# Experts 1 to 14: third matrix in 512 columns, the next expert's first matrix around the second, two of twelve weight rests on GpSimd

## The chip, the core and the metric

The kernel runs on one core of a Trainium2 chip. The metric is device time in microseconds (us), the median of several executions. The engines are named as in the profile: PE is TensorE, with its weight loads as PEld; ACT is ScalarE, DVE is VectorE, POOL is GpSimd, SP is SyncE, which issues most DMAs.

## What is computed

A small network runs from end to end: two layers of a mixer with a mixture of experts behind each, and then a second block. The change lies in the mixture of experts, which runs once in each of the two layers, over 512 tokens in layer 0 and 256 in layer 1:

```python
for e in range(N_EXPERTS):                       # 16 experts
    hid = jax.nn.silu(tok @ w1[e]) * (tok @ w3[e])   # w1, w3: 1024 x 512
    out = out + gate[:, e:e + 1] * (hid @ w2[e])     # w2: 512 x 1024
```

Only two gates of a token are not zero. So the kernel gathers for each expert the rows of its own tokens, at most 128, and runs the three matrices over those.

## The kernel before

All weights stream from DRAM, in the order of `w_all`, through a ring of three slots of 2 MB (`ring`, 128 partitions by 4096 numbers). An expert has three blocks, its first, third and second matrix (w1, w3, w2), one in each slot. SP loads a slot as soon as the four quarters of the block before in that slot have been used up (line 647).

Float32 products are made from two rounded parts. ACT rounds a quarter of a block (128x1024) into `w_hi` (the high part, line 1673), DVE subtracts it from the ring and writes the rest into `w_lo` (line 2343, called a rest below). Both are single buffers of four quarters, so quarter q of the next block may be written when PE has used quarter q of this one. The rest of the last quarter of a block also tells SP that the slot is free (`split_signal`). PE then makes three products for each piece: high by high, low by high, high by rest (lines 913 and 767).

`turn` (line 932) is the order of one expert on PE, and ACT (1696) and DVE (2361) have their own `turn`. On PE an expert is:

1. w1 in four quarters of 6 matmuls of 512 columns (`quarter`, line 908), which ends in `f_u1`.
2. w3 in two halves of 256 columns, 4 quarters of 12 matmuls of 256 columns. Each half ends in `f_u3`, so DVE can multiply the first half by the gate (`gate_half`, line 2352) while PE makes the second.
3. Transposes of the hidden values (`turn_hidden`, line 929), two for each half, and the eight transposes of the next expert's rows (`turn_rows`, line 922).
4. w2, four quarters of 6 matmuls of 512 columns (line 767), which ends in `f_d`. ACT then copies the result into `ey` (line 1718), waits for that copy, and issues its store to `y_d` (line 1720).

ACT also rounds the copied rows (`copy_rows`, line 1657, with DVE's half at 2336), applies Silu (line 1699) and rounds the hidden values (`hidden_hi`, line 1678, with DVE's `hidden_lo` at 2357). Experts 2 to 13 run in a loop of two experts, and the first and the last two are written out. POOL only gathers rows (line 677) and, at the end of the layer, the expert results (lines 683 and 687): first the lower row of each token, then, when the store of expert 14 has landed, the upper one. Expert 15 stays on the chip. DVE adds both up (line 2425) and PE turns the sum back (line 998), with spare matmuls ahead of it (`warm`, line 740).

The order on each engine is written out by hand, and semaphores join the engines. Before expert 0, DVE writes one-hot tables of the tokens' places (`hot`, line 2282), which PE needs for the token lists.

Of the kernel before, what the change touches and what calls it, by code (L numbers as in the profile page):

```python
# [179 lines left out]
def build(nc, w_all, h0, smalls, rpb, cst_d, ca_d, cb_d, cc_d, sel_d, toep_d, xtok_d, y_d, out_d):  # L180
    ctx = ExitStack()
    with ctx:
# [243 lines left out]

        DW_MIX, DW_MO, DW_RET, DW_RETO, DW_Z, DW_LAST = 4, 24, 32, 80, 96, 96 + 96
# [237 lines left out]
        def _(pool):  # L665
            def gather(layer):
# [4 lines left out]
                for e in range(1, EXPERTS):  # L671
                    if e == 2:
                        pool.wait_ge(ix_rdy, 2 * layer + 2)
                    if e >= 2:

                        pool.wait_ge(f_x, EXPERTS * layer + e - 1)
# [45 lines left out]
        def _(pe):  # L722
# [74 lines left out]
            def router(layer):  # L797
# [51 lines left out]
                for k in range(KT):  # L849
                    last = chain(ps[:, k // 4, (k % 4) * P:(k % 4 + 1) * P],  # L850
                                 [(xtok[:, t, k * P:(k + 1) * P], first_slots[:, t]) for t in tts])
                last.then_inc(f_x, 1)
# [23 lines left out]
            def routed(layer):  # L876
# [4 lines left out]
                c = EXPERTS * layer  # L881
                base = B_MOE0 if layer == 0 else B_MOE1
# [25 lines left out]
                def quarter(e, j, n, q, to, ks, cols, first, final, done=None):  # L908
# [6 lines left out]
                    last.then_inc(split_used if done is None else done, 1)  # L915

                def turn_rows(e, j, half_e):
                    pe.wait_ge(xg_ld[layer][j], half_e * 16 + 16 * j)
                    pe.wait_ge(f_xa, e + c)
# [12 lines left out]
                def turn(e, j, first, last_e, half_e):  # L932
                    some = not (first and j == 0)
                    pe.wait_ge(f_xa, e + (c + 1))
                    pe.wait_ge(f_xd, e + (c + 1))
                    if some:

                        pe.wait_ge(f_s, e + c)
                    if first and j == 1:
                        pe.wait_ge(ix_rdy, 2 * layer + 2)  # L940
                        if layer == 0:
                            mod_cols_of(15, 7, after=9)
                    for q in range(4):
                        quarter(e, j, 0, q, ps[:, 2, :], (2 * q, 2 * q + 1), 512, q == 0, q == 3, f_u1 if q == 3 else None)
                    if some:

                        pe.wait_ge(f_h, e * 2 + 2 * c)
                    for q in range(4):
# [3 lines left out]
                                f_u3 if q % 2 else None)  # L952
                        if q == 2:

                            pe.wait_ge(f_h, e * 2 + (2 * c + 1))
                            if some:

                                pe.wait_ge(f_he, e * 2 + 2 * c)
                            turn_hidden(j, 0)
                    if not last_e:  # L960
                        turn_rows(e + 1, 1 - j, half_e + j)
                    if first and j == 0:
# [6 lines left out]
                    if some:  # L969

                        pe.wait_ge(f_ya, e + c)
                    for k in range(4):
                        if k == 2:
                            pe.wait_ge(f_he, e * 2 + (2 * c + 2))
                        quarter_wait(e, 2, k)
                        for n in range(2):
                            cols = slice(n * 512, (n + 1) * 512)
                            last = three_terms(ps[:, 5 + n, :], ehT_hi[:, k], ehT_lo[:, k], w_hi[:, k, cols], w_lo[:, k, cols],
                                               k == 0, k == 3)
                            if k == 3:  # L980
                                last.then_inc(f_d, 1)
                        if k < 3:
                            last.then_inc(split_used, 1)
# [4 lines left out]
                for j in range(2):  # L988
                    turn(j, j, True, False, 0)
                with pe.Fori(1, EXPERTS // 2 - 1) as i:  # L990
                    for j in range(2):
                        turn(i * 2 + j, j, False, False, i)
                for j in range(2):
                    turn(EXPERTS - 2 + j, j, False, j == 1, EXPERTS // 2 - 1)
# [31 lines left out]
            def dense(layer):  # L1026
                for s_, n in ((f_x, 15), (f_u1, 16), (f_u3, 32), (f_ht, 32), (f_d, 32), (ix_mm, 2), (f_c, 8),
                              (split_used, 128)):
# [10 lines left out]
            def experts(layer):  # L1039
# [6 lines left out]
                w = [slot(base + j) for j in range(3)]  # L1046
                w1 = w[0].rearrange("p (k m) -> p k m", k=KT)
                w1 = [w1[:, :, m * P:(m + 1) * P] for m in range(4)]

                w3 = w[1].rearrange("p (c k m) -> p c k m", c=2, k=KT)  # L1050
                w3 = [w3[:, m // 2, :, m % 2 * P:(m % 2 + 1) * P] for m in range(4)]
                w2 = w[2].rearrange("p (k m) -> p k m", k=4)
# [4 lines left out]
                with pe.Fori(0, EXPERTS) as e:  # L1057
                    for m in range(4):

                        pe.wait_ge(hid_rdy, e * 4 + (u0 + m + 1))  # L1060
                        for j, wj, done in ((0, w1, up1), (1, w3, up3)):
                            if m == 0:
                                arrive_e(e, base + j)
                            chain(ps[:, 2 * (m % 2) + j, 0:n],
                                  [(wj[m][:, k], XT[:, k, t0:t0 + n]) for k in range(KT)]).then_inc(done, 1)
                            if m == 3:
                                release(base + j)
                    arrive_e(e, base + 2)
                    pe.wait_ge(hid_rdy, e * 4 + (u0 + 6))
                    for m in range(8):  # L1070

                        pe.wait_ge(dn_free, e * 8 + (d0 + m + 1))
                        chain(ps[:, 4 + m % 2, 0:n],
                              [(w2[:, k, m * P:(m + 1) * P], hid[:, k, 0:n]) for k in range(4)]).then_inc(dn_mm, 1)
                    release(base + 2)
# [491 lines left out]
        def _(act):  # L1567
# [78 lines left out]
            def routed(layer):  # L1646
# [12 lines left out]
                def split(e, n, qs):  # L1659

                    b = base + n
                    for q in qs:
                        if q == 0:
                            act.wait_ge(w_full[b % SLOTS], e * 16 + 16 * (b // SLOTS + 1))
                        if (n, q) == (1, 3):
                            act.wait_ge(f_u1, e + (c + 1))
                        elif n == 2 and q % 2:
                            act.wait_ge(f_u3, e * 2 + (2 * c + 1 + q // 2))
                        elif q < 3:
                            act.wait_ge(split_used, e * 8 + (8 * c + (1, 4, 7)[n] + (q // 2 if n == 2 else q)))  # L1670
                        elif layer or not isinstance(e, int) or e:
                            act.wait_ge(f_d, e * 2 + 2 * c)
                        nc.scalar.activation(w_hi[:, q], slot(b, "p (q c) -> p q c", q=4)[:, q], ACT.Copy).then_inc(hi_rdy, 1)  # L1673
# [22 lines left out]
                def turn(e, j, first, last_e, half_e):  # L1696
                    split(e, 1, range(4))
                    act.wait_ge(f_u1, e + (c + 1))
                    nc.scalar.activation(es[:, j], ps[:, 2, :], ACT.Silu).then_inc(f_s, 1)
                    split(e, 2, (0, 1, 2))  # L1700
                    if first and j == 0:
                        act.wait_ge(x_st, 64 if layer == 0 else 96)
                    hidden_hi(e, 0)
                    split(e, 2, (3,))
                    hidden_hi(e, 1)
                    if not last_e:
                        copy_rows(e + 1, 1 - j)
                        split(e + 1, 0, range(4))
                    else:
                        lower_rows(range(nt))  # L1710
                    act.wait_ge(f_d, e * 2 + (2 * c + 2))
                    if not first:

                        act.wait_ge(y_st[layer][j], half_e * 16)
                    if last_e:
                        last_hi()
                        return
# [4 lines left out]
                early = 2 if layer == 0 else 3  # L1722
# [1386 lines left out]
```

## Time and profile before

| | us |
|---|---|
| median of 3 runs | 1727.56 (1726.68 to 1731.23) |
| the profiled execution | 1723.7 |
| its span in the trace | 1721.9 |
| PE busy | 1661.8 (97%) |
| DVE busy | 1154.4 (67%) |
| ACT busy | 1008.9 (59%) |
| POOL busy | 64.9 (4%) |

The span lies 1.8 us under the time of its execution, and that execution 3.9 us (0.2%) under the median. Matmuls are pipelined: a matmul's own duration is longer than the distance to the next, so PE's pace is read from the distance of starts. The two mixtures lie at about 311 to 622 us and 970 to 1272 us of the span.

### The profile page before, as it was taken

The page shows a single profiled execution, that of the slowest core. Times are in us where ns is not written, and L with a number is a line of the kernel's source. Part 1 is how long each engine was busy: PE and PEld are TensorE (multiplying, and loading weights), DVE is VectorE, ACT ScalarE, POOL GpSimd, SP SyncE. Part 2 cuts the span into 40 slices and gives each one's busy share as a digit, 9 for nine tenths or more (in the row PEclk, how much of TensorE's full clock was granted, in tenths as well). Part 3 has the DMA queues.
Part 4 walks back from the last instruction along what each step waited for, and adds up shares of the span by engine and source line. Part 5 has one row for each costly group of instructions (what it writes and reads, how often), then busy time and mean ns, then how long its engine had stood idle before and what let it go on. Part 6 is the DMA issues. An engine that isn't in the chain of part 4 may idle for free.

```text
span 1721.9 us, 29951 instructions
## 1 busy us (share of the span) xinstructions
PE 1661.8 (97%) x12176; PEld 1426.4 (83%) x12176; DVE 1154.4 (67%) x1594; ACT 1008.9 (59%) x1335; POOL 64.9 (4%) x66
## 2 busy tenths in 40 slices
PE   6999999999999999999999899999999999999998
PEld 4787676889888868888989688888878998897688
DVE  5432874799989985343366798998975687544564
ACT  4322763588888876224354588888865573454561
POOL 0000000000000010000000000000000000100100
PEclk9999999999999999999999999999999999999999
DMA  8745215899999964223574599999974554274612
GB/s 345 216 131 235 111 49 207 316 405 404 404 409 407 390 256 150 87 95 147 196 286 186 189 387 411 400 408 406 395 275 152 191 191 154 74 232 160 165 57 74
DMA packets 52556, 419.79 MB, mean 244 GB/s; under 512 B 16980, under 2 KB 18132, under 8 KB 30048
## 3 DMA queue, kind: packets, MB, share of 16 engines
q1 hardware_dynamic: 26416, 364.56, 53.4%
q0 software_dynamic: 8304, 31.64, 6.1%
q10 hardware_dynamic: 17728, 22.02, 3.9%
q8 instruction: 83, 1.36, 0.3%
q14 instruction: 25, 0.20, 0.0%
HBM read 398.23 MB, written 19.97 MB: 243 GB/s over the span
## 4 chain that ended last, share of the span: by engine, by line
PE 84%; DVE 7%; DMA 4%; ACT 2%; issue 2%; POOL 0%; SPq 0%; ACTq 0%; DVEq 0%; POOLq 0%
PE ps L767 50%; PE ps L913 17%; PE ps L728 4%; DMA ring<-w_all 3%; PE ps L751 2%; PE ps L922 1%; DVE w_lo L2343 1%; PE ps L1158 1%; PE ps L1169 1%; PE ps L1184 1%; PE ps L929 1%; DMA y_d<-arena 1%; PE ps L774 1%; PE ps L807 1%; PE ps L1373 1%
## 5 line engine op out<-in xcount | busy, mean ns | idle before, releaser
L2343 DVE TENSOR_TENSOR w_lo<-ring,w_hi 128x1024 fp32r<-128x1024 f32 x384 | 452.2, 1220 | 49.3 <-ACT w_hi L1673 48.0
L1673 ACT ACTIVATE w_hi<-ring 128x1024 fp32r<-128x1024 f32 x384 | 397.8, 1058 | 101.4 <-PE ps L913 60.0
L767 PE MATMUL ps<-XT_lo,arena_r 128*128 128x256 f32 (+1 forms) x1712 | 384.8, 300 | 2.6 <-DVE arena L3022 1.3
L767 PEld LDWEIGHTS ps<-XT_lo,arena_r 128*128 128x128 f32 x1712 | 281.3, 190 | 17.9 <-issue 3.5
L913 PE MATMUL ps<-w_hi,x_hi 128*128 128x256 f32 (+1 forms) x768 | 250.0, 325 | 5.7 <-issue 4.4
L913 PE MATMUL ps<-w_lo,x_hi 128*128 128x256 f32 (+1 forms) x768 | 245.4, 320 | 0.0
L913 PE MATMUL ps<-w_hi,x_lo 128*128 128x256 f32 (+1 forms) x768 | 245.4, 320 | 0.0
L767 PE MATMUL ps<-arena_r 128*128 128x512 f32 (+1 forms) x656 | 230.6, 359 | 6.6 <-DVE arena_r L2526 2.5
L767 PE MATMUL ps<-XT_lo,ring_r 128*128 128x256 f32 x640 | 180.7, 282 | 0.0
L2200 DVE TENSOR_TENSOR ring_r<-ring,arena_r 128x1024 fp32r<-128x1024 f32 x96 | 114.0, 1222 | 98.2 <-ACT arena_r L1575 98.1
L913 PEld LDWEIGHTS ps<-w_hi,x_hi 128*128 128x128 f32 x768 | 146.5, 191 | 23.5 <-issue 7.3
L767 PE MATMUL ps<-w_hi,arena_r 128*128 128x512 f32 x512 | 160.7, 395 | 0.0
L913 PEld LDWEIGHTS ps<-w_hi,x_lo 128*128 128x128 f32 x768 | 146.8, 191 | 10.3
L913 PEld LDWEIGHTS ps<-w_lo,x_hi 128*128 128x128 f32 x768 | 146.6, 191 | 10.4
L767 PEld LDWEIGHTS ps<-arena_r 128*128 128x128 f32 x656 | 122.7, 188 | 25.5 <-DVE XT_lo L2549 4.2
L2218 DVE TENSOR_TENSOR ring_r<-ring,arena_r 128x1024 fp32r<-128x1024 f32 x48 | 58.6, 1225 | 114.5 <-ACT arena_r L1644 114.3
L767 PE MATMUL ps<-arena_r,ring_r 128*128 128x512 f32 (+1 forms) x400 | 134.3, 336 | 0.0
L767 PE MATMUL ps<-arena_r,XT_lo 128*128 128x512 f32 (+1 forms) x352 | 124.4, 391 | 2.3 <-DVE ring_r L2200 2.3
L767 PEld LDWEIGHTS ps<-XT_lo,ring_r 128*128 128x128 f32 x640 | 121.0, 189 | 0.0
L767 PEld LDWEIGHTS ps<-w_hi,arena_r 128*128 128x128 f32 x512 | 93.8, 188 | 17.9
L1575 ACT ACTIVATE arena_r<-ring 128x1024 fp32r<-128x1024 f32 x96 | 96.7, 1053 | 17.7 <-PE ps L767 17.4
L767 PE MATMUL ps<-w_lo,arena_r 128*128 128x512 f32 x256 | 99.8, 390 | 0.0
(384 smaller groups left out, 2635.8 us busy)
## 6 DMA issues: line engine op xcount, KB each, us to landing
ring<-w_all SPq DMA_DIRECT2D x172, 2048.0 KB, 9.6
y_d<-arena ACTq DMA_DIRECT2D x30, 512.0 KB, 10.0
arena<-toep_d POOLq DMA_DIRECT2D x16, 384.0 KB, 11.7
arena<-rpb ACTq DMA_DIRECT2D x16, 192.0 KB, 3.8
xtok_d<-arena ACTq DMA_DIRECT2D x6, 512.0 KB, 3.0
hT<-h SPq DMA_DIRECT2D x2, 1024.0 KB, 6.9
arena<-cb_d POOLq DMA_DIRECT2D x1, 1536.0 KB, 11.8
arena<-cc_d POOLq DMA_DIRECT2D x1, 959.0 KB, 9.5
```

The source lines that it names most:

```text
L728: last = nc.tensor.matmul(out, a, b, start=(i == 0), stop=(i == len(pairs) - 1))
L751: last = nc.tensor.matmul(ps[32 * j:32 * j + 32, bank, 0:P], c2s[:, 2 * k:2 * k + 32], w[:, k, j * P:(j + 1) * P], start=(k == 0), stop=(k ...
L767: last = nc.tensor.matmul(out, a, b, start=(first and i == 0), stop=(final and i == 2))
L774: last = nc.tensor.matmul(ps[:, bank, 0:b - a], weight, squares_of(i)[:, k], start=(k == first), stop=(k == KT - 1))
L807: last = nc.tensor.matmul(ps[32 * j:32 * j + 32, 0, 0:n], w[:, 16 * k:16 * k + 32], XT[:, k, t0:t0 + n], start=(k < 4), stop=(k >= 4))
L913: last = nc.tensor.matmul(to, x[:, j, k], w[:, q, i * cols:(i + 1) * cols], start=(first and i == 0 and m == 0), stop=(final and i == len( ...
L922: last = nc.tensor.transpose(ps[:, k // 4, (k % 4) * P:(k % 4 + 1) * P], xg[:, j, k * P:(k + 1) * P], ident)
L1575: nc.scalar.activation(z_hi(p), z_part(p, ring), ACT.Copy).then_inc(dw_hi, 1)
L1673: nc.scalar.activation(w_hi[:, q], slot(b, "p (q c) -> p q c", q=4)[:, q], ACT.Copy).then_inc(hi_rdy, 1)
L2200: nc.vector.tensor_tensor(z_part(p, ring_r), z_part(p, ring), as_f32(z_hi(p)), ALU.subtract).then_inc(dw_lo, 1)
L2218: nc.vector.tensor_tensor(part_of(n, p % 4, p // 4 in RET_V, ring_r), part_of(n, p % 4, p // 4 in RET_V, ring), as_f32(ret_hi(p)), ALU.sub ...
L2343: nc.vector.tensor_tensor(w_lo[:, q], slot(base + n, "p (q c) -> p q c", q=4)[:, q], as_f32(w_hi[:, q]), ALU.subtract).then_inc(*split_sig ...
```

## The change

For experts 1 to 14, w3 is made in 512 columns like w1: 24 matmuls instead of 48. Then no half of the hidden values is there early, so other work is put between: the first two quarters of the next expert's w1 come ahead of this expert's w2, and the last two behind it. The three slots therefore hold w3 of expert e; half of w1 of e + 1 and half of w2 of e; the other halves of both. The gate multiply is one instruction of 512 columns instead of two of 256, and so is ACT's rounding of the hidden values. The rests of the last quarter of two blocks of three move to POOL, which gathers in the same queue. Expert 0's rows are copied in two halves, and DVE writes its one-hot tables ahead of the first two rests. Expert 15 keeps the old order, and so does expert 0 up to its w2. The path for unevenly spread tokens (`dense`), which is not taken here, is adapted to the new layout.

```diff
 POOL, gather
-                for e in range(1, EXPERTS):
-                    ...
+                def last_rest(e, n):
+                    pool.wait_ge(hi_rdy, 12 * (c + e) + 4 * n + 4)
+                    pool.wait_ge(lo_rdy, 9 * (c + e) + 3 * n + 3)
+                    nc.gpsimd.tensor_tensor(w_lo[:, 3], slot(base + n, "p (q c) -> p q c", q=4)[:, 3], as_f32(w_hi[:, 3]),
+                                            ALU.subtract).then_inc(*split_signal(base + n, 3))
+                for e in range(1, 4):
+                    rows(e)
+                for e in range(1, EXPERTS - 1):
+                    if e > 1:
+                        last_rest(e, 1)
+                    if e + 3 < EXPERTS:
+                        rows(e + 3)
+                    last_rest(e + 1, 0)
 PE, routed
+                def turn(e, j, half_e):
+                    pe.wait_ge(f_h, e * 2 + 2 * c)
+                    for q in range(4):
+                        quarter(e, j, 1, q, ps[:, 3, :], (2 * q, 2 * q + 1), 512, q == 0, q == 3, (f_u3, 2) if q == 3 else None)
+                        if q == 0:
+                            turn_rows(e + 1, 1 - j, half_e + j)
+                    rows_copied(e + 1)
+                    pe.wait_ge(f_s, e + (c + 1))
+                    for q in range(4):
+                        if q == 2:
+                            pe.wait_ge(f_he, e * 2 + (2 * c + 1))
+                            pe.wait_ge(f_ya, e + c)
+                            second_matrix(e, ((e, 2, 2), (e, 2, 3), (e + 1, 0, 0), (e + 1, 0, 1)))
+                        quarter(*((e, 1 - j, 2) if q < 2 else (e + 1, 1 - j, 0)), q, ps[:, 2, :], (2 * q, 2 * q + 1), 512,
+                                q == 0, q == 3, (f_u1, 1) if q == 3 else None)
+                        if q == 0:
+                            pe.wait_ge(f_h, e * 2 + (2 * c + 2))
+                            pe.wait_ge(f_he, e * 2 + 2 * c)
+                            turn_hidden(j, 0)
+                            turn_hidden(j, 1)
 ACT, routed
+                def turn(e, j, half_e):
+                    split(e, 1, (3,))
+                    gate(e, j)
+                    split(e, 2, (0,))
+                    copy_rows(e + 1, 1 - j)
+                    split(e, 2, range(1, 4))
+                    act.wait_ge(f_ht, e * 2 + (2 * c + 2))
+                    nc.scalar.activation(ehT_hi, ps[:, 4, :].rearrange("p (k s) -> p k s", k=4), ACT.Copy).then_inc(f_hh, 2)
+                    split(e + 1, 0, range(4))
+                    split(e + 1, 1, (0,))
+                    rows_of_y(e, j, half_e)
+                    split(e + 1, 1, (1, 2))
 DVE, routed
+                def turn(e, j):
+                    ...
+                    split(e, 2, (0,))
+                    copy_rows(e + 1, 1 - j)
+                    split(e, 2, (1,))
+                    dve.wait_ge(f_u3, e * 2 + (2 * c + 2))
+                    dve.wait_ge(f_s, e + (c + 1))
+                    nc.vector.tensor_tensor(eh[:, j], es[:, j], ps[:, 3, :], ALU.mult).then_inc(f_h, 2)
+                    split(e, 2, (2,))
+                    hidden_lo(e, 0)
+                    split(e, 2, (3,))
+                    hidden_lo(e, 1)
+                    split(e + 1, 0, (0, 1))
+                    ...
+                    split(e + 1, 0, (2,))
+                    ...
+                    split(e + 1, 1, (0, 1))
+                    ...
+                    split(e + 1, 1, (2,))
-                split(0, 0, (0, 1))
                 for t in range(nt - 2):
                     hot(t, 2, EXPERTS)
+                split(0, 0, (0, 1))
+                for b in range(2):
+                    dve.wait_ge(f_xa, c + layer + b + 1)
+                    last = nc.vector.tensor_tensor(x_lo[:, 0, 4 * b:4 * b + 4], ps[:, b, :].rearrange("p (k s) -> p k s", k=4),
+                                                   as_f32(x_hi[:, 0, 4 * b:4 * b + 4]), ALU.subtract)
+                last.then_inc(f_xd, 1)
                 tokens(1, 1, 2)
-                copy_rows(0, 0)
                 split(0, 0, (2, 3))
 blocks of w_all, in loading order
+        out = [w1[0], w3[0], w2[0], w1[1]]
+        for e in range(1, EXPERTS - 1):
+            out += [w3k[e], np.concatenate([w1[e + 1][:, :half], w2[e][:, :half]], 1),
+                    np.concatenate([w2[e][:, half:], w1[e + 1][:, half:]], 1)]
+        return np.stack(out + [w3[EXPERTS - 1], w2[EXPERTS - 1]])
```

Here `split(e, n, q)` on ACT and DVE counts quarters in the order of the slots: (e, 1, q) is w3 of e, (e, 2, 0) and (e, 2, 1) hold w1 of e + 1, (e, 2, 2) to (e + 1, 0, 1) hold w2 of e, and (e + 1, 0, 2) and (e + 1, 0, 3) the rest of w1 of e + 1.

## Rows read from the trace of the kernel before

**Rows 1.** Windows: stretch, length, busy us of PE, PEld, DVE, ACT, POOL, clock, DMA share, GB/s.
```profile
480.00:520.00 40.00, 40.00 (x251) 35.89 (x250) 36.52 (x40) 33.43 (x39) 2.60 (x2) 1.00 1.00 407
...
480.00:500.00 20.00, 20.00 (x129) 18.11 (x127) 18.48 (x20) 16.76 (x19) 1.30 (x1) 1.00 1.00 411
```

**Rows 2.** DMA issues of 466:530: line, count, KB each, median us to landing.
```profile
ring<-w_all SPq DMA_DIRECT2D x11, 2048.0 KB, 9.9
```

**Rows 3.** Chain that ended last, 320:600 and 560:640: start, length, what.
```profile
466.58 5.46 PE ps L767 x24
...
573.99 0.87 PE ps L922 x8
...
575.09 5.47 PE ps L767 x24
```

**Rows 4.** Waits of 440:580: who waited for whom, us in total, times, longest.
```profile
PEld ps L913 <- DVE w_lo L2343: 1.7, 4, 0.4
ACT w_hi L1673 <- DMA ring<-w_all: 1.0, 2, 0.8
```

**Rows 5.** Timeline of PE: start, length, line, operation, shape.
```profile
490.09 0.39 PE L913 MATMUL ps<-w_hi,x_hi 128*128 128x512 f32 x1
...
495.53 0.28 PE L913 MATMUL ps<-w_hi,x_hi 128*128 128x256 f32 x1
...
496.85 0.28 PE L913 MATMUL ps<-w_lo,x_hi 128*128 128x256 f32 x1
```

**Rows 6.** Timeline of ACT, one expert, and the store copy of the next.
```profile
491.26 1.00 ACT L1718 ACTIVATE arena<-ps 128x1024 f32<-128x1024 f32 x1
...
492.98 3.90 ACT L1673 ACTIVATE w_hi<-ring 128x1024 fp32r<-128x1024 f32 x4 [0.71 <-PE ps L913]
496.79 0.57 ACT L1699 ACTIVATE arena<-ps 128x512 f32<-128x512 f32 x1
497.26 1.05 ACT L1673 ACTIVATE w_hi<-ring 128x1024 fp32r<-128x1024 f32 x1
...
509.22 1.00 ACT L1718 ACTIVATE arena<-ps 128x1024 f32<-128x1024 f32 x1
...
511.27 2.01 ACT L1673 ACTIVATE w_hi<-ring 128x1024 fp32r<-128x1024 f32 x2 [1.05 <-PE ps L913]
```

**Rows 7.** Timeline of DVE, the rests of one block.
```profile
494.07 4.63 DVE L2343 TENSOR_TENSOR w_lo<-ring,w_hi 128x1024 fp32r<-128x1024 f32 x4 [1.46 <-ACT w_hi L1673]
```

**Rows 8.** Groups by line and form, 330:590: count, busy us, mean ns, idle before.
```profile
L2343 DVE TENSOR_TENSOR w_lo<-ring,w_hi 128x1024 fp32r<-128x1024 f32 x171 | 201.3, 1219 | 21.6 <-ACT w_hi L1673 21.1
...
L2357 DVE TENSOR_TENSOR arena_r<-ps,arena_r 128x256 fp32r<-128x256 f32 x28 | 11.8, 421 | 0.6
...
L2289 DVE CAST arena_r<-ps 128x512 fp32r<-128x512 f32 x1 | 0.7, 692 | 1.4 <-PE ps L728 1.4
```

**Rows 9.** Timelines of DVE and PE ahead of expert 0 of layer 0.
```profile
312.36 2.36 DVE L2343 TENSOR_TENSOR w_lo<-ring,w_hi 128x1024 fp32r<-128x1024 f32 x2 [4.56 <-ACT w_hi L1673]
314.64 3.96 DVE L2282 TENSOR_TENSOR arena<-cst,arena 128x1792 bf16<-128x1792 f32 x2
...
317.15 0.24 PE L728 MATMUL ps<-tok_bf,arena 128*128 128x2 bf16 x4 [1.05 <-issue]
320.10 0.76 PE L913 MATMUL ps<-w_hi,x_hi 128*128 128x512 f32 x1 [2.71 <-issue]
```

**Rows 10.** Chain that ended last, around the ends of the two mixtures.
```profile
608.34 1.89 POOL arena L687
...
621.22 0.66 PE ps L998 x4
...
1268.23 3.47 PE ps L740 x16
```

**Rows 11.** Timelines of ACT and PE at the end of layer 0's mixture.
```profile
599.53 1.01 ACT L1718 ACTIVATE arena<-ps 128x1024 f32<-128x1024 f32 x1
...
617.20 2.33 PE L740 MATMUL ps<-cst 128*128 128x512 bf16 x10
```

More of the change, by code:

```diff
@@ L930, in turn_hidden, with rows_copied, first_matrix, second_matrix @@
                     last.then_inc(f_ht, 1)
-                def turn(e, j, first, last_e, half_e):
-                    some = not (first and j == 0)
-                    pe.wait_ge(f_xa, e + (c + 1))
+                def rows_copied(e):
+                    pe.wait_ge(f_xa, e + (cx + 1))
                     pe.wait_ge(f_xd, e + (c + 1))
[L936 to L942, printed above, removed]
-                    for q in range(4):
-                        quarter(e, j, 0, q, ps[:, 2, :], (2 * q, 2 * q + 1), 512, q == 0, q == 3, f_u1 if q == 3 else None)
-                    if some:
+                def first_matrix(e, j):
+                    for q in range(4):
+                        quarter(e, j, 0, q, ps[:, 2, :], (2 * q, 2 * q + 1), 512, q == 0, q == 3, (f_u1, 1) if q == 3 else None)
+                def second_matrix(e, quarters):
+                    for k, (e2, n2, q) in enumerate(quarters):
+                        if k == 2:
+                            pe.wait_ge(f_he, e * 2 + (2 * c + 2))
+                        quarter_wait(e2, n2, q)
+                        for n in range(2):
+                            cols = slice(n * 512, (n + 1) * 512)
+                            last = three_terms(ps[:, 5 + n, :], ehT_hi[:, k], ehT_lo[:, k], w_hi[:, q, cols], w_lo[:, q, cols],
+                                               k == 0, k == 3)
+                            if k == 3:
+                                last.then_inc(f_d, 1)
+                        if k < 3:
+                            last.then_inc(split_used, 1)
+                def turn_halved(e, j, last_e):
+                    if last_e:
                         pe.wait_ge(f_h, e * 2 + 2 * c)
@@ L968, in turn @@
                     turn_hidden(j, 1)
-                    if some:
+                    if last_e:
                         pe.wait_ge(f_ya, e + c)
[L972 to L983, printed above, removed]
+                    second_matrix(e, [(e, 2, q) for q in range(4)])
+                def turn(e, j, half_e):
[18 more added lines that the diff above has]
+                            turn_hidden(j, 1)
                 list_rows(1, range(1, 2))
@@ L987, in routed @@
                     warm(3, 3)
-                for j in range(2):
-                    turn(j, j, True, False, 0)
+                rows_copied(0)
+                first_matrix(0, 0)
+                turn_halved(0, 0, False)
+                rows_copied(1)
+                pe.wait_ge(f_s, c + 1)
+                pe.wait_ge(ix_rdy, 2 * layer + 2)
+                if layer == 0:
+                    mod_cols_of(15, 7, after=9)
+                first_matrix(1, 1)
+                turn(1, 1, 0)
                 with pe.Fori(1, EXPERTS // 2 - 1) as i:
                     for j in range(2):
-                        turn(i * 2 + j, j, False, False, i)
-                for j in range(2):
-                    turn(EXPERTS - 2 + j, j, False, j == 1, EXPERTS // 2 - 1)
+                        turn(i * 2 + j, j, i)
+                turn(EXPERTS - 2, 0, EXPERTS // 2 - 1)
+                turn_halved(EXPERTS - 1, 1, True)
                 def turn_tile(t, m):
```

216 lines of the change are left out of this document (133 added, 83 removed).

## The prediction, made before the change was run

> **What bounds the kernel now.** I read the table of busy time first, and it names PE. It is an average over stages, so I then read the stage that the change touches, in the windows of the expert loop [rows 1]: in 40 us PE is busy for all 40.00 at a granted clock of 1.00, DVE for 36.52, ACT for 33.43, POOL for 2.60, and the DMA share is 1.00. Two resources have no idle time there, PE and DMA. One expert takes (575.09 - 466.58) / 6 = 18.085 us, from w2 to w2 [rows 3]. It moves 7.34 MB (three blocks of 2.097, a gather and a store of 0.524 each), which is 406 GB/s, as the windows show.
>
> Which of the two ends last? The waits of 140 us say PE: it waited 1.7 us for rests, and ACT 1.0 us for a landing [rows 4]. Blocks mostly land in time, though each needs 9.9 us from its issue [rows 2], and three are issued in 18.085. So PE sets the pace, and DMA is close behind: the fastest stretch moved 411 GB/s [rows 1], which would be 7.34 / 411 = 17.86 us for an expert.
>
> **1. Third matrix in 512 columns.** The duration of a matmul is longer than the distance to the next, so I take starts [rows 5]. 24 matmuls of 512 columns take 495.53 - 490.09 = 5.44 us, 0.227 each, a quarter of six 1.36; eleven of 256 columns take 496.85 - 495.53 = 1.32, 0.120 each. So w3 falls from 48 x 0.120 = 5.76 to 5.44: PE saves 0.32 us for each expert and would need 17.77. 28 experts change (14 in each layer): -9.0 us, if PE stayed the one that ends last.
>
> **2. The new order closes a ring over ACT, DVE and PE.** With 512 columns no half of the hidden values is early, so the way from one w2 to the next has less beside it. In the new code: f_d, the copy of y, rounding of (e,1,1), (e,1,2) and (e,1,3), Silu, rounding of (e,2,0); then on DVE its rest, the row copy, the rest of (e,2,1), the gate multiply; then on PE the hidden transposes, one quarter of w1 and four of w2, which give f_d again.
> ACT [rows 6]: from the y copy to the next rounding 492.98 - 491.26 = 1.72 (with its wait and the store's issue), and 511.27 - 509.22 = 2.05 at the end of a loop turn, every second expert, so 0.165 more on the mean. A rounding takes (496.79 - 492.98) / 4 = 0.95, three 2.86. Silu takes 497.26 - 496.79 = 0.47, the last rounding 1.06 to its end. Sum 6.11.
> DVE: four rests take 4.63, one alone 1.22 [rows 7, 8], so one in a row (4.63 - 1.22) / 3 = 1.14. The row copy has a rest's shape, so three cost 3.41. The multiply of 512 columns from PSUM stands in no row; a cast of that shape from PSUM takes 0.69 [rows 8], and half the columns 0.42, so bounds are 0.69 and 0.84. I take 0.69, the row of the same shape.
> PE: four transposes 0.87 / 2 = 0.44 [rows 3], five quarters 6.80. Hand-overs between engines I set at 0.35 in all (0.03 to 0.16 each; in [rows 6, 7] DVE's first rest starts 494.07 - 492.98 - 1.05 = 0.04 after ACT's first rounding ends).
> Ring: 6.11 + 3.41 + 0.69 + 0.44 + 6.80 + 0.35 = 17.80, with the loop's share 17.97. That is longer than PE's 17.77 and DMA's 17.86, so the ring ends last and most of PE's saving becomes waits of PE. (17.97 - 18.085) x 28 = **-3.2 us**.
>
> **3. Two rests on GpSimd.** They take 2.28 us of each expert's work off DVE, which has 40 - 36.52 idle now; the ring holds neither of the two. No row shows POOL at such work, so its duration p is bounded by DVE's: 1.22 below, 2.44 above (one pass for each of two inputs). I take the middle, 1.83. From the hidden transposes PE has 0.44 + 6 x 1.36 = 8.60 us until it needs POOL's rest of (e+1,0,3). The other way takes transposes 0.60, ACT's rounding 0.60, two hidden rests of 0.33 (0.42 alone [rows 8]), four rests, 4.64 with a wait, and hand-overs: 6.71 + p. No stall up to p = 1.89, so **0** at 1.83; at 2.44 a stall of 0.55. The wait on POOL also holds the gather of rows e + 3 behind it (2.60 us for two [rows 1]); its rows are needed two experts later, so that costs nothing. SP waits for POOL's rest before it loads that slot again, p instead of 1.14 after DVE's third rest; with DMA this close that is the DMA rival's door.
> The Trainium skill, "GPSIMD Engine Reference", section 3, Performance versus the Vector engine, gives a subtraction-like op of 2048 numbers 4497 ns on GpSimd against 2293 on VectorE. By that p is an estimate of 2.25, the stall 0.36, the period 18.13 and the sum 4.5 us higher than mine; no run here shows it.
>
> **4. Entry.** Ahead of expert 0 of layer 0, DVE idles 4.56 us and then makes two rests, and two one-hot tables for 3.96 [rows 9]. With the tables first, they fall into that idle time, and PE goes from its token list (317.15 + 0.24 = 317.39) straight to w1 instead of at 320.10: **-2.7 us**. Bounds: 0 if the tables' inputs come late, -4.0 if all of it counts. The first matmul there takes 0.76 us against 0.39 in the loop [rows 5, 9], so PE starts slow either way. In layer 1 the tables were ahead already: 0.
>
> **5. Tail.** w2 of expert 14 now has half of expert 15's w1 ahead of it, two quarters, 2.72 us, so its store comes so much later against PE's work. In layer 0 that store is on the way to the end: copy 599.53, gather 608.34, turn 621.22, while PE was free at 617.20 and filled the time with spare matmuls [rows 10, 11]. So **+2.7 us**, between 0 and that. In layer 1, 3.47 us of spare matmuls stand ahead [rows 10] and cover it: 0.
>
> **Sum.** -3.2 + 0 - 2.7 + 2.7 = -3.2. The profiled execution took 1723.7, so 1720.5; that execution lies 3.9 under the median of the runs, so on the median 1727.56 - 3.2 = **1724.4**. Differences under 0.3%, 5.2 us, can't be told from no change. Its own range, with entry and tail at their bounds and the multiply at 0.84 (+4.2), is 1720 to 1731.
>
> **Rivals.**
> *Exclusion (slower).* Both a rest on POOL and a rest on DVE read two operands from SBUF. If one holds the other off, the place that decides is the ring: counted from the start of the y copy, DVE ends its rest of (e,1,2) at 1.72 + 1.05 + 0.03 + 1.14 + 1.22 = 5.16, POOL's rest of (e,1,3) starts at 5.20, and DVE's rest of (e,2,0) is due at 6.14, as ACT's rounding ends. With a hand-over of 0.04 back it would start p - 0.90 later, each expert. At p = 1.22 the period is 18.29 and the time 1727.6 + 5.7 = 1733; at 1.83 it is 18.90, +22.8, **1750**; at 2.44 it is 19.51, 1767. It loses from p = 1.02 on, below my lower bound. POOL's other rest meets only DVE's (e+1,1,0), which has time. For it: the new order leaves only 0.94 us between the two, and nothing hides DVE's step. Against it: no row shows the two engines at such work at once.
> The Trainium skill, "SBUF — State Buffer", Who interferes with whom, says just this: a VectorE instruction with two SBUF inputs contends with a GpSimd instruction that reads SBUF, and the second fully blocks. With the page's duration, 2.25, the time would be an estimate of 1762; the trace neither agrees nor differs.
> *More give (faster).* If the ring's hand-overs are shorter than I count, DMA's 17.86 ends last, as PE's 17.77 is lower still: -0.225 x 28 = -6.3, **1721**; without the tail's cost 1719. For it: only 0.11 us of the ring's many steps. Against: ACT's steps are measured, not guessed.
> *DMA sets the pace (same).* The share is 1.00 now [rows 1]; slots are held longer, and the period stays 18.085: **1727.6**. Then ACT's waits for landings grow from 1.0 us in 140.
> *POOL slow, no exclusion (slower).* p = 2.44: period 17.77 + 0.55 = 18.32, +6.6: **1734**.
>
> **How the numbers follow.** Exclusion is the one rival with a large price, and it is a property of two engines that the trace can't show, so it gets much. Chances: forecast 0.30 (same 0.24, faster 0.06), exclusion 0.35 (slower 0.33, same 0.02), more give 0.15 (faster), DMA 0.10 (same), POOL slow 0.10 (slower 0.07, same 0.03). Together faster 0.21, same 0.39, slower 0.40. The range runs from 1717 (more give, with the entry near its bound) to 1762 (exclusion with p = 2.24, two thirds of the way from my middle to the upper bound). That leaves out about a third of exclusion's 0.35, and some 0.04 below.
>
> **What would show it.** The distance of w2 groups: 17.86 or less (more give), 17.97 (ring), 18.1 (DMA), 18.3 (POOL slow), 18.9 and more (exclusion). POOL's subtractions give p directly, alone and beside DVE. Under exclusion DVE's rest of (e,2,0), or its start against ACT's rounding, is longer by p - 0.90, and PE waits for DVE ahead of the transposes; with POOL slow, PE waits for POOL ahead of (e+1,0,3). Step 4 is right if w1 of expert 0 starts near 317.4, step 5 if the gather of expert results moves later by 2.7 against w2 of expert 15. What would make the prediction wrong: a p outside 1.22 to 2.44, or a wait in the new order that is not in my ring.

## The result, and the profile after

The changed kernel takes 1763.49 us (median; 1762.04 to 1765.09) against 1727.12 for the kernel before on the same chip: the ratio is 1.0199, 95% interval 1.0181 to 1.0217, so 36 us slower. The forecast was 1724.4 with a range up to 1762. The profiled execution has a span of 1761.0.

The loss lies in the loop. From the y copy of expert 2 to that of expert 14 (layer 0) an expert took (599.53 - 382.70) / 12 = 18.07 us before (599.53 is in [rows 11]):

```profile
382.70 1.01 ACT L1718 ACTIVATE arena<-ps 128x1024 f32<-128x1024 f32 x1
```

After the change the two copies are at:

```profile
385.69 1.03 ACT L1788 ACTIVATE arena<-ps 128x1024 f32<-128x1024 f32 x1 [0.38 <-PE ps L788]
...
619.98 1.03 ACT L1788 ACTIVATE arena<-ps 128x1024 f32<-128x1024 f32 x1 [0.24 <-PE ps L788]
```

(619.98 - 385.69) / 12 = 19.52 (ACT's timeline: start, length, line, operation). Layer 1 gives 19.46. Over these 24 experts that is 34 of the 36 us. All periods in the table below are taken in this way, in layer 0 and layer 1.

The windows after (columns as in [rows 1]), beside the 40.00 of PE and the 407 GB/s there:

```profile
480.00:520.00 40.00, 38.33 (x174) 29.55 (x173) 33.93 (x30) 30.74 (x34) 13.11 (x6) 1.00 0.98 374
```

PE has idle time now, and no other engine is full, so a chain of waits sets the pace. DMA moves less, though its share is still 0.98: 374 GB/s at 0.98 here, 407 at 1.00 before, so the share does not tell how much is moved. The groups of 340 to 590 (count, busy us, mean ns, idle before) give what no row of before could:

```profile
L689 POOL TENSOR_TENSOR w_lo<-ring,w_hi 128x1024 fp32r<-128x1024 f32 x24 | 57.6, 2400 | 158.6 <-DVE w_lo L2456 158.6
...
L2456 DVE TENSOR_TENSOR w_lo<-ring,w_hi 128x1024 fp32r<-128x1024 f32 x129 | 181.6, 1435 | 33.8 <-ACT w_hi L1754 33.6
```

A rest on GpSimd takes p = 2.40 us, near the upper bound of 2.44. And the mean of DVE's own rests went from 1219 ns [rows 8] to 1435, with the same shape and operands. The timelines of POOL and DVE show which ones grew:

```profile
482.74 2.40 POOL L689 TENSOR_TENSOR w_lo<-ring,w_hi 128x1024 fp32r<-128x1024 f32 x1 [8.93 <-DVE w_lo L2456]
488.88 2.40 POOL L689 TENSOR_TENSOR w_lo<-ring,w_hi 128x1024 fp32r<-128x1024 f32 x1 [3.75 <-DVE w_lo L2456]
...
483.40 2.81 DVE L2456 TENSOR_TENSOR w_lo<-ring,w_hi 128x1024 fp32r<-128x1024 f32 x1 [0.81 <-ACT w_hi L1754]
486.37 2.36 DVE L2456 TENSOR_TENSOR w_lo<-ring,w_hi 128x1024 fp32r<-128x1024 f32 x2 [0.16 <-ACT w_hi L1754]
490.20 2.17 DVE L2456 TENSOR_TENSOR w_lo<-ring,w_hi 128x1024 fp32r<-128x1024 f32 x1 [1.46 <-ACT w_hi L1754]
492.29 1.21 DVE L2449 TENSOR_TENSOR x_lo<-ps,x_hi 128x1024 fp32r<-128x1024 f32 x1
```

POOL's two rests end at 485.14 and 491.28. DVE's rests that begin inside them end at 486.21 and 492.37, 1.07 and 1.09 us after POOL's end by these rounded rows, as if their work had begun only there. Over both layers POOL makes 54 rests; in 52 of them a rest of DVE begins, and each of the 52 ends 1.08 to 1.09 us after POOL's end, whether it has become 1.67 or 3.06 us long. The pair that runs clear of POOL takes 2.36 for two, as before. So VectorE's rest stands still while GpSimd's runs. The row copy behind it (492.29) ends at 493.50, and PE starts its next quarter at 493.69. By the ring I mean the circle of waits over ACT, DVE and PE of the prediction's step 2; the three buffers of the weights are called slots. The ring goes on to the gate multiply:

```profile
494.55 0.68 DVE L2502 TENSOR_TENSOR arena<-arena,ps 128x512 f32<-128x512 f32 x1
```

It ends at 495.23, and PE's hidden transposes (L953) follow at once. The chain that ended last shows both longer waits of PE:

```profile
481.37 1.23 DVE w_lo L2456
...
482.74 2.40 POOL w_lo L689
485.14 0.04 issue
485.18 3.03 PE ps L937 x12
488.21 0.87 PE ps L946 x8
489.08 4.09 PE ps L937 x18
493.18 0.51 issue
493.69 1.65 PE ps L937 x6
495.34 0.62 PE ps L953 x4
```

At 485.18 PE had been waiting for GpSimd's rest of (e+1,0,3): its last matmul before started at 484.55, so 485.18 - 484.55 - 0.23 = 0.40 us. At 493.69 it had been waiting for the row copy: 0.67 more than the pace from the start at 492.79. At the transposes another 0.12 goes to the multiply.

### The profile page after: what moved, and what is told of

It is laid out like the page before. It is cut to its first block, busy times and chain, and to the rows that moved or that the text cites. A ratio compares the mean times of both kernels' runs of the same rounds, so it can differ in the third digit from the quotient of the medians.

```text
span 1761.0 us, 28630 instructions
## 1 busy us (share of the span) xinstructions
PE 1678.2 (95%) x11504; PEld 1380.9 (78%) x11504; DVE 1163.8 (66%) x1514; ACT 1001.6 (57%) x1309; POOL 206.3 (12%) x120
## 4 chain that ended last, share of the span: by engine, by line
PE 67%; DVE 13%; DMA 8%; issue 5%; ACT 4%; POOL 3%; SPq 0%; ACTq 0%; DVEq 0%; POOLq 0%
PE ps L788 42%; PE ps L937 10%; DMA ring<-w_all 7%; DVE w_lo L2456 6%; PE ps L749 3%; POOL w_lo L689 3%; PE ps L772 2%; ACT w_hi L1754 1%; PE ps L953 1%; PE ps L1227 1%; PE ps L1238 1%; PE ps L946 1%; PE ps L1253 1%; ACT arena_r L1814 1%; PE ps L795 1%
## 5 line engine op out<-in xcount | busy, mean ns | idle before, releaser
L2456 DVE TENSOR_TENSOR w_lo<-ring,w_hi 128x1024 fp32r<-128x1024 f32 x330 | 459.2, 1419 | 73.4 <-ACT w_hi L1754 73.0
L937 PE MATMUL ps<-w_hi,x_hi 128*128 128x512 f32 (+1 forms) x544 | 218.2, 401 | 28.4 <-issue 13.3
L937 PE MATMUL ps<-w_lo,x_hi 128*128 128x512 f32 (+1 forms) x544 | 206.4, 379 | 0.0
L937 PE MATMUL ps<-w_hi,x_lo 128*128 128x512 f32 (+1 forms) x544 | 205.6, 378 | 0.0
L689 POOL TENSOR_TENSOR w_lo<-ring,w_hi 128x1024 fp32r<-128x1024 f32 x54 | 129.7, 2402 | 366.8 <-DVE w_lo L2456 366.8
L937 PEld LDWEIGHTS ps<-w_hi,x_hi 128*128 128x128 f32 x544 | 102.4, 188 | 70.4 <-issue 27.7
L682 POOL DMA_INDIRECT arena<-xtok_d,slot_tok x30 | 47.8, 1594 | 654.9 <-DVE slot_tok L2406 630.3
L937 PEld LDWEIGHTS ps<-w_lo,x_hi 128*128 128x128 f32 x544 | 102.3, 188 | 20.1
L937 PEld LDWEIGHTS ps<-w_hi,x_lo 128*128 128x128 f32 x544 | 102.8, 189 | 14.9
```

The costliest lines, as they stand in the source:

```text
L689: nc.gpsimd.tensor_tensor(w_lo[:, 3], slot(base + n, "p (q c) -> p q c", q=4)[:, 3], as_f32(w_hi[:, 3]), ALU.subtract).then_inc(*split_sig ...
L937: last = nc.tensor.matmul(to, x[:, j, k], w[:, q, i * cols:(i + 1) * cols], start=(first and i == 0 and m == 0), stop=(final and i == len( ...
L2456: nc.vector.tensor_tensor(w_lo[:, q], slot(base + n, "p (q c) -> p q c", q=4)[:, q], as_f32(w_hi[:, q]), ALU.subtract).then_inc(*split_sig ...
```

## The experiments

The theories: A1, GpSimd's rest of (e,1,3) holds off VectorE's rest of (e,2,0) on the ring; A2, GpSimd is merely slow, and PE waits for its rest of (e+1,0,3); B or D, the new order has a longer way than counted; C, blocks land late, since slots are held longer.

The runs were made on several chips, each with the kernel before beside it, so times are compared by the ratio.

| run | median us | ratio to before (95%) | us for an expert, layer 0, 1 |
|---|---|---|---|
| the change | 1763.49 | 1.0199 (1.0181 to 1.0217) | 19.52, 19.46 |
| e1_all_dve | 1735.14 | 1.0036 (1.0019 to 1.0054) | 18.53, 18.28 |
| e2_pool_w3 | 1764.46 | 1.0207 (1.0179 to 1.0234) | 19.42, 19.49 |
| e3_pool_w1 | 1742.54 | 1.0080 (1.0053 to 1.0107) | 18.64, 18.75 |
| e4_psum | 1753.68 | 1.0144 (1.0117 to 1.0171) | 19.30, 19.13 |
| e5_dve_less | 1728.06 | 0.9987 (0.9974 to 1.0000) | 18.05, 18.09 |
| e6_before_less | 1726.41 | 0.9981 (0.9970 to 0.9993) | 18.07, 18.07 |
| e7_psum_less | 1738.77 | 1.0041 (1.0025 to 1.0057) | 18.48, 18.56 |
| e8_store_pool | 1723.03 | 0.9964 (0.9945 to 0.9984) | 17.99, 17.95 |
| e9_before_store_pool | 1723.80 | 0.9987 (0.9974 to 1.0000) | 17.96, 17.95 |
| e10_before_entry | 1726.89 | 1.0001 (0.9991 to 1.0011) | 18.07, 18.07 |
| e11_store_pool_less | 1718.91 | 0.9954 (0.9938 to 0.9970) | 17.92, 17.92 |

### GpSimd's rests taken away, both and one by one

```diff
 e1_all_dve: POOL
-                    if e > 1:
-                        last_rest(e, 1)
                     ...
-                    last_rest(e + 1, 0)
 DVE, turn
-                    if isinstance(e, int) and e == 1:
-                        split(e, 1, (3,))
+                    split(e, 1, (3,))
                     ...
-                    split(e + 1, 0, (2,))
+                    split(e + 1, 0, (2, 3))
```

> The changed kernel with both weight rests of GpSimd given back to VectorE; the order of the matrices stays. Theory A (GpSimd's rests are the loss: they exclude VectorE's rests and come late): no POOL rest is left, the ring over ACT and DVE sets the pace with one rest more on DVE (DVE ends the rest of (e,1,3) at 6.30 after the y copy starts, not 6.14), so about 18.13 us for an expert and 1722 to 1730 us in all. Theory B (the new order of the matrices is itself the loss, by a wait that the prediction did not count): an expert keeps 19.3 us or more, 1750 us or more.

Period 18.53 and 18.28, 1735.14 us. GpSimd's two rests cost 28 of the 36 us, so A holds for most of it. But the rest, 0.36% slower than before, lies above what A left, and theory B's 19.3 is as far off: something else in the new order loses a few tenths of a us for each expert. That is taken up below. The 28 us hold all that the two rests do: they keep VectorE off, they make PE wait, and they free two of three slots later.

e2_pool_w3 makes only the second half of these edits (the rest of (e+1,0,3) goes back to DVE), e3_pool_w1 only the first.

> The changed kernel with only the rest of (e,1,3) on GpSimd, the one of (e+1,0,3) back on VectorE. Exclusion (A1): VectorE's rest of (e,2,0) is still held off by about 1.0 to 1.5 us and the row copy behind it is late for TensorE, so about 18.8 to 19.4 us for an expert, 1745 to 1762 us. Slow GpSimd alone (A2, what ends last is TensorE's wait for the rest of (e+1,0,3)): that wait is gone, about 18.1, 1722 to 1730 us.

> The changed kernel with only the rest of (e+1,0,3) on GpSimd, the one of (e,1,3) back on VectorE. A1 (the loss is made at (e,1,3)): only the direct wait of TensorE stays, 0.5 us, so about 18.3 to 18.5 us for an expert, 1731 to 1738 us; VectorE's rest of (e+1,1,0) still takes 2.8 us beside GpSimd, at no cost. A2 (the loss is made at (e+1,0,3)): about 19.5, 1760 us.

With the rest of (e,1,3) alone on GpSimd the whole loss is there: 19.42, 1764.46 us, A1 as expected and against A2. With the rest of (e+1,0,3) alone it is 18.64 to 18.75, 1742.54 us, 4.5 us more than the top of what A1 expected; PE's wait for GpSimd is there, and blocks that land late once more (in 440 to 580 ACT waits 10.5 us for landings). The two costs don't add: either rest alone, less e1's time, gives 29 and 7 us, both together 28. A reading of this that no run shows by itself: while the ring is late, PE's wait at the other place fits inside the same delay.

### Is it the operand in SBUF?

```diff
+                def split_psum(e, n, bank):
+                    dve.wait_ge(hi_rdy, e * 12 + (q0 + 4 * n + 1))
+                    nc.vector.tensor_tensor(w_lo[:, 0], slot(base + n, "p (q c) -> p q c", q=4)[:, 0],
+                                            ps[:, bank:bank + 2, :].rearrange("p b c -> p (b c)"),
+                                            ALU.is_equal).then_inc(*split_signal(base + n, 0))
-                    split(e, 2, (0,))
+                    split_psum(e, 2, 4)
                     ...
-                    split(e + 1, 1, (0, 1))
+                    split_psum(e + 1, 1, 0)
+                    split(e + 1, 1, (1,))
```

> The changed kernel, with GpSimd's two rests as they are, but VectorE's two instructions beside them ((e,2,0) and (e+1,1,0)) read their second operand from PSUM in place of SBUF and compare in place of subtracting, so these two of twelve rests are left out of the products. Exclusion between a rest on GpSimd and a VectorE instruction with two operands in SBUF: both take 1.2 us as without GpSimd beside them, TensorE's wait behind the row copy goes, its direct wait for GpSimd of 0.4 to 0.5 us stays: about 18.3 us for an expert, 1728 to 1738 us. If VectorE is slowed by GpSimd in some other way (any instruction, whatever it reads): they stay at 2.2 to 2.8 us and the time at 1763.

The instructions beside GpSimd, in the timelines of POOL and DVE:

```profile
480.43 2.41 POOL L689 TENSOR_TENSOR w_lo<-ring,w_hi 128x1024 fp32r<-128x1024 f32 x1 [8.62 <-DVE w_lo L2456]
486.56 2.41 POOL L689 TENSOR_TENSOR w_lo<-ring,w_hi 128x1024 fp32r<-128x1024 f32 x1 [3.72 <-DVE w_lo L2456]
...
481.04 1.22 DVE L2462 TENSOR_TENSOR w_lo<-ring,ps 128x1024 fp32r<-128x1024 f32 x1 [0.75 <-ACT w_hi L1754]
...
487.38 1.22 DVE L2462 TENSOR_TENSOR w_lo<-ring,ps 128x1024 fp32r<-128x1024 f32 x1 [0.97 <-ACT w_hi L1754]
488.52 1.22 DVE L2449 TENSOR_TENSOR x_lo<-ps,x_hi 128x1024 fp32r<-128x1024 f32 x1
```

Both run inside a rest of GpSimd (480.43 to 482.84, 486.56 to 488.97) and take 1.22 us, and so does the row copy, which has one operand in PSUM as well. Over both layers 46 of the comparing instructions and 25 row copies begin inside a rest of GpSimd, and each takes 1.22 us. The comparison is another operation too, but the row copies are subtractions, and they run beside GpSimd for 0.43 to 0.85 us without a loss. So exclusion needs two operands in SBUF on VectorE's side; with one of them in PSUM there is none. GpSimd's 2.40 is the same in either case.

The time was missed, though: 1753.68 us, not 1728 to 1738. With the exclusion gone an expert takes only 0.2 to 0.3 us less than in the change, and 10 of the 36 us come back. In 440 to 580 ACT waited 15.4 us for landings, PE's weight loads 10.6 for GpSimd:

```profile
ACT w_hi L1754 <- DMA ring<-w_all: 15.4, 7, 3.4
PEld ps L937 <- POOL w_lo L689: 10.6, 13, 1.1
```

### Late blocks

e5_dve_less and e6_before_less are e1_all_dve and the kernel before, e7_psum_less is e4_psum, with this in SP's loop:

```diff
-                            sp.dma_start(slot(n + j), w_all[e * 3 + (n + j)]).then_inc(w_full[(n + j) % SLOTS], 16)
+                            sp.dma_start(slot(n + j)[:, 0:BLK * 7 // 8], w_all[e * 3 + (n + j)][:, 0:BLK * 7 // 8]).then_inc(
+                                w_full[(n + j) % SLOTS], 16)
```

> All rests on VectorE and the new order, as in the first run, but in the loop of loads only the first 7 of 8 columns of each block are transferred (the last eighth of a slot keeps older weights), so an expert moves 6.55 in place of 7.34 MB. Theory C (what the new order loses without GpSimd, 18.3 to 18.5 us against the ring's 18.0 to 18.1, are blocks that land late, since a slot is held longer): the slack between landing and first use comes back, an expert takes 17.9 to 18.1 us, 1720 to 1727 us. Theory D (a longer way over ACT, DVE and PE than counted): it stays at 18.3 to 18.5, 1731 to 1737 us.

> The kernel before with the same 7 of 8 columns of each block. If TensorE sets its pace, as the prediction read: an expert keeps 18.05 to 18.09 us, 1724 to 1728 us. If the transfers set it: it falls to 17.95 or less, 1723 us or less.

> GpSimd's two rests, VectorE's two instructions beside them with an operand from PSUM (as in the fourth run, two of twelve rests left out), and 7 of 8 columns of each block. Theory C: what was left of the loss there beyond TensorE's wait for GpSimd were late blocks, so an expert takes 18.2 to 18.4 us, 1727 to 1735 us. Theory D: it stays at 19.2, 1752 us.

e5: 18.05 and 18.09, as theory C expected (its time, 1728.06, is 1 us above the range). The kernel before doesn't change with the same cut (18.07), so there the transfers hold nothing up. e7: 18.48 and 18.56, 0.1 above the 18.2 to 18.4 expected (and 1738.77 us, 4 above the range) but far from 19.2, with ACT's waits for landings down from 15.4 to 0.9. The waits of ACT for landings in 440 to 580, of e1_all_dve and e5_dve_less (the kernel before has 1.0 us in [rows 4]):

```profile
ACT w_hi L1751 <- DMA ring<-w_all: 7.9, 8, 1.4
```

```profile
ACT w_hi L1752 <- DMA ring<-w_all: 1.7, 3, 0.6
```

Where it comes from: a slot is held from ACT's first rounding out of it to SP's next issue into it. In 440 to 560 the three slots of the kernel before were held 6.60, 5.90 and 7.5 us, 20.0 in all, and a block had landed 0.1 to 3 us ahead of its first rounding. In e1_all_dve they are held 6.75, 7.4 and 8.4, 22.5 in all, and the lead is down to 0.1 us in about half the cases. With GpSimd's rests they are held longer still: 8.2, 9.0 and 9.5 us, 26.7 in all, in the change, and 25.7 in e4_psum; about half of the blocks there have a lead of 0.1 us too.

So the changed kernel has two limits close together. With both in place an expert takes 19.5 us, without the exclusion 19.1 to 19.3 (e4_psum), without the exclusion and with less to transfer 18.5 (e7_psum_less). The change with its exclusion and less to transfer was not run, so how the 28 us divide between the two stays open.

### A faster version, and what PE needs by itself

The ring goes over ACT's y copy and the issue of its store. e8_store_pool is e1_all_dve with the store issued by GpSimd, which has time now:

```diff
 ACT, rows_of_y
-                    act.wait_ge(f_ya, e + (c + 1))
-                    act.dma_start(y_d[bass.ds(e * P, P)], ey[:, j]).then_inc(y_st[layer][j], 16)
 POOL
-                for e in range(1, EXPERTS - 1):
-                    if e + 3 < EXPERTS:
-                        rows(e + 3)
+                for e in range(EXPERTS - 1):
+                    pool.wait_ge(f_ya, c + e + 1)
+                    pool.dma_start(y_d[bass.ds(e * P, P)], ey[:, e % 2]).then_inc(y_st[layer][e % 2], 16)
+                    if e + 4 < EXPERTS:
+                        rows(e + 4)
```

> All rests on VectorE and the new order, and the store of an expert's result is issued by GpSimd, not by ACT, which takes 0.5 to 0.7 us out of the ring over ACT. Theory C (late blocks): the ring was not what ended last, so 18.2 to 18.5 us for an expert, 1729 to 1737 us. Theory D (the ring): 17.8 to 17.9, 1716 to 1722 us.

It is faster than both kernels: 1723.03 us, 0.36% under the kernel before (0.16 to 0.55%). The windows and ACT's timeline of e8_store_pool:

```profile
480.00:520.00 40.00, 40.00 (x191) 32.80 (x190) 36.33 (x36) 32.99 (x36) 3.53 (x4) 1.00 1.01 415
```

```profile
490.96 1.03 ACT L1787 ACTIVATE arena<-ps 128x1024 f32<-128x1024 f32 x1
491.89 2.94 ACT L1753 ACTIVATE w_hi<-ring 128x1024 fp32r<-128x1024 f32 x3
...
598.32 1.03 ACT L1787 ACTIVATE arena<-ps 128x1024 f32<-128x1024 f32 x1
```

The next rounding starts 0.93 us after the copy, not 1.72 [rows 6], PE is busy for all 40.00 again, and the six experts from 8 to 14 of layer 0 take (598.32 - 490.96) / 6 = 17.89 each; over the twelve of the table it is 17.99 and 17.95. Theory C had expected no gain here, theory D 1716 to 1722: neither alone is right. The slots are held 22.5 us in all here too, and about half of the blocks have a lead of 0.1 us, but ACT's waits for landings in 440 to 580 are down from 7.9 to 3.9:

```profile
ACT w_hi L1753 <- DMA ring<-w_all: 3.9, 6, 1.2
```

So a slot that is held longer does not cost by itself. In e1_all_dve the waits for landings fall on an ACT that is on the ring; with 0.8 us taken out of the ring most of them fit, which is a reading of these rows and has no run of its own.

Is 17.89 held by transfers, and does the move of the store pay by itself? e11_store_pool_less is e8_store_pool with the cut of SP's loop shown above. e9_before_store_pool moves the store in the kernel before in the same way, behind the gather of rows e + 3.

> The new order, all rests on VectorE, the store on GpSimd (the fastest so far), with 7 of 8 columns of each block (the last eighth of a slot keeps older weights). If transfers hold the 17.88 us: an expert falls to TensorE's own 17.75 to 17.80 us, 1716 to 1720 us. If TensorE alone holds it: 17.85 to 17.90, 1721 to 1724 us.

> The kernel before, with the store of an expert's result issued by GpSimd in place of ACT, nothing else. If the gain of moving the store (in the run with the new order, 17.88 us for an expert) belongs to the new order, where ACT is on the ring: TensorE's own work still sets the pace here, 18.05 to 18.09 us for an expert, 1725 to 1729 us. If the move pays by itself (transfers run more smoothly): 17.95 or less, 1722 us or less.

e11 takes 17.92 in both layers with less to transfer, and PE waits for no other engine there, so 17.9 is what PE needs in the new order. (Its time, 1718.91, lies in the range of the other alternative; by the ratios, 0.9938 to 0.9970, it can't be told from e8.) e9 came to 17.95 (1723.80 us), next to the second of its two alternatives, each expert alike, where the kernel before alternates between 17.95 and 18.22. The reason given with that alternative, smoother transfers, is not shown: with less to transfer (e6_before_less) the kernel before kept its 18.07.

```profile
492.23 1.00 ACT L1727 ACTIVATE arena<-ps 128x1024 f32<-128x1024 f32 x1
493.13 1.99 ACT L1682 ACTIVATE w_hi<-ring 128x1024 fp32r<-128x1024 f32 x2
...
510.18 1.00 ACT L1727 ACTIVATE arena<-ps 128x1024 f32<-128x1024 f32 x1
511.08 1.99 ACT L1682 ACTIVATE w_hi<-ring 128x1024 fp32r<-128x1024 f32 x2
```

At the end of a loop turn ACT's next rounding now starts 0.90 after the copy, not 2.05 [rows 6]. So the store gave 18.07 - 17.95 = 0.12 us for each expert. The new order added 17.95 - 17.89 = 0.06 in experts 8 to 14 of layer 0, and nothing over the twelve experts of the table (17.99 and 17.95 against 17.96 and 17.95). The times of e8 and e9 can't be told apart (0.9945 to 0.9984, and 0.9974 to 1.0000).

### The entry alone

```diff
-                split(0, 0, (0, 1))
                 for t in range(nt - 2):
                     hot(t, 2, EXPERTS)
-                tokens(1, 1, 2)
+                split(0, 0, (0, 1))
                 copy_rows(0, 0)
+                tokens(1, 1, 2)
```

> The kernel before, with the one-hot tables ahead of the first two rests and the row copy ahead of the token list, nothing else. By step 4 of the prediction w1 of expert 0 in layer 0 starts about 0.2 us after the token list, not 2.9 us, and the whole is 2.0 to 2.8 us shorter, about 1724 to 1726 us, at the edge of what can be told. If the tables' inputs come late: no difference in the start.

The start came as expected and the time did not: PE starts w1 of expert 0 at 317.17, 0.15 us after the start of its token list, not 2.95; but the ratio is 1.0001.

```profile
317.02 0.24 PE L728 MATMUL ps<-tok_bf,arena 128*128 128x2 bf16 x4 [1.05 <-issue]
317.17 0.47 PE L913 MATMUL ps<-w_hi,x_hi 128*128 128x512 f32 x1
```

PE then waits 1.67 us at 324.38, 0.90 at 328.26 and 0.93 at 330.73 (starts against its pace); ACT waits 4.7 us for landings in 316 to 345, where it had waited for none. The y copy of expert 0 comes 0.7 us earlier against the token list, and that is lost in the spread of runs. PE's clock differs too (windows of the kernel before, then of e10_before_entry):

```profile
320.00:324.00 4.00, 3.90 (x9) 3.14 (x10) 4.00 (x3) 0.91 (x1) 0.17 (x1) 0.50 1.02 436
```

```profile
320.00:324.00 4.00, 2.88 (x13) 2.06 (x11) 2.75 (x2) 1.99 (x3) 0.00 (x0) 1.00 0.99 422
```

After an idle gap of 2.71 us [rows 9] the granted clock was 0.50, which is 1.2 GHz; without the gap it was 1.00, 2.4 GHz.

## Why the prediction was wrong, step by step

**Step 3 failed, in both of its halves.** The forecast took the middle of its bounds, p = 1.83, and no exclusion. Measured: 2.40, and exclusion. The term of step 3 in the sum was 0; the two rests cost 28 us. The rival was right in mechanism and place: by its formula the ring starts p - 0.90 = 1.50 us later and an expert takes 17.97 + 1.50 = 19.47 us; 19.52 and 19.46 were measured, and e2_pool_w3 shows the place, e4_psum the operand. That the price agrees to 0.05 us is in part luck: without the exclusion an expert still takes 19.1 to 19.3, by late blocks for the most part (18.5 with less to transfer), which the rival did not count. Step 3 had named where they come from, that SP waits for POOL's rest before it loads a slot again, and put nothing on it. The rival had 0.35, the largest single chance, and stood ahead of the forecast's own 0.30, yet the predicted time was the forecast's. The range ended at 1762 because I stopped two thirds of the way up to 2.44; p lies nine tenths of the way from the middle, and the time 1.5 us beyond the range. The Trainium skill's rule, "SBUF — State Buffer", Who interferes with whom, agrees with the traces: 2.17 and 2.81 us beside GpSimd with two operands in SBUF, 1.22 with one. The Trainium skill's duration for GpSimd ("GPSIMD Engine Reference", section 3, Performance versus the Vector engine) gave an estimate of 2.25, where 2.40 was measured.

**POOL's direct stall**, p - 1.89, would be 0.51 at 2.40; the trace has 0.40, and about 0.55 with the slower first matmul behind it in e7_psum_less (18.48 against 17.9).

**Step 2 held.** With GpSimd and late blocks out of the way (e5_dve_less) the ring gives 18.05, where 17.97 was counted, or 18.13 with the rest of (e,1,3) back on DVE. The multiply took 676 to 681 ns, 0.69 counted.

**Step 1 was mis-sized.** PE was to need 17.77; it needs 17.9. Of the 18.085 before, about 0.12 was ACT's store at the end of a loop turn, not PE's own work, as e9_before_store_pool shows. Against the 17.95 there the wider third matrix saved 0.06 us an expert at most, not 0.32: from start to start, in experts 8 to 12 of layer 0, w1 and w3 together take 11.27 us in e9 and 11.18 in e8_store_pool (w2 5.54 and 5.57). The rows in the middle of a group [rows 5] leave out that the first matmul of a group is about 0.1 later than the pace, and the new order has w1 cut in two.

**The DMA rival was named and undersized.** I kept it as "no gain", 18.085; in e1_all_dve it makes 18.3 to 18.5. In the changed kernel it is not "no gain" but a second limit, 19.1 to 19.3 us, right under the exclusion's. The share of 1.00 in the window [rows 1] could not say how much was left (e8 moves 415 GB/s at 1.01, the change 374 at 0.98); the sum of the times for which slots are held, 20.0 us before and 26.7 after, shows what the new order asked for.

**Step 4:** the start was right (2.80 us earlier against the token list, 2.7 forecast). In the changed kernel the y copy of expert 0 comes 2.4 us earlier against that list; alone in the old order only 0.7. "PE starts slow either way" was wrong.

**Step 5** can't be judged in the changed kernel, where PE is late itself. In e1_all_dve the first turn of the sum comes 629.08 - 606.64 = 22.44 us behind the last y copy, 21.69 before (621.22 - 599.53). GpSimd waits for the store of expert 14 in both, e1_all_dve first, then the kernel before:

```profile
616.89 0.94 POOL L705 DMA_INDIRECT arena<-y_d,tok_row  x1 [8.03 <-DMA y_d<-arena]
```

```profile
608.34 1.89 POOL L687 DMA_INDIRECT arena<-y_d,tok_row  x1 [8.45 <-DMA y_d<-arena]
```

So the store is on the way to the end, as the step said; its 2.7 us are not shown by any run.

## What to carry to other kernels

Before work is moved to GpSimd, list what VectorE does in the microseconds beside it: an instruction there with two operands in SBUF stands still until GpSimd's ends, one with an operand in PSUM doesn't, and the price is that of the place on the ring, not that of the engine's idle time. A reordering that holds the buffers of a weight stream longer can pay for it although no transfer was added: add up the holding times (22.5 us for 20.0 cost 0.2 to 0.5 us an expert while ACT had no room, and less than 0.1 once it had). When one limit is taken away, expect the next close behind: without the exclusion only 10 of 36 us came back. And look at which engine issues a store: moving it gave 0.12 us an expert, the new order 0.06 at most.

## What the runs showed that was not expected

GpSimd took 2.37 to 2.43 us for a 128x1024 subtraction whatever VectorE did, and VectorE's rest that began inside it ended 1.08 to 1.09 us after GpSimd's end in 52 of 52 cases. VectorE shows this as a longer instruction, not as a wait. A rest of VectorE that began first and was still running when GpSimd's started is in no trace, so what GpSimd does then stays open. A store issued by ACT at the end of a loop turn made the turn 0.27 us longer in the kernel before, though PE was busy all the time in the windows; without it each expert took 17.95 us. An idle gap of PE of 2.71 us was followed by a granted clock of 0.50 in the four microseconds from 320, and the start without that gap by 1.00.
